# Sparse attention stage: one order of work per engine from a list scheduler, and another order of tiles

### Which function is being tuned?

```python
def dsa_attend(q, iq, iw, qpos, k, v, ik, topk):
    s = jnp.einsum('bqhd,bsd->bqhs', iq.astype(F32), ik.astype(F32)) * (IDX_DH ** -0.5)
    index_score = jnp.einsum('bqh,bqhs->bqs', iw.astype(F32), jax.nn.relu(s))
    limit = (qpos // CHUNK + 1) * CHUNK
    ...
    index_score = jnp.where(admissible[None], index_score, NEG)
    _, idx = lax.top_k(index_score, topk)          # topk = 256
    ...
    p = jax.nn.softmax(logits, axis=-1)
    return jnp.einsum('bqhk,bqkhd->bqhd', p, vg.astype(F32)).astype(q.dtype)

x = post_norm(x, jnp.einsum('btm,md->btd', mixed, w_out), 1.0 + gt2, 1.0, ln2_g, ln2_b)
```

### What was edited?

`third_order()` and `rounds()` go. `third_tasks()` writes every step as a task with an engine, an assumed cost and lag in nanoseconds, the tasks that it needs, and a wished time in units of tiles; `third_schedule()` simulates the five engines and gives each its own order (TensorE's fixes the turns of the PSUM pairs). The order of tiles becomes 1, 3, 16, 2, 15, 4, 14, 5, ... 10, 9, 0. The loads of the sample's keys and values are separate tasks, the key buffer has three copies instead of two, and the junk outputs of the counts have two copies each instead of one, with the wait on the second-last count. The scale-and-add of a norm (`affine`) is a task of its own and no longer tied to the next tile's constants; the stores of a tile are two tasks. Operations and their shapes stay as they are. Cut:

```diff
-def rounds(streams):
-...
-TILES = [1, 3, 5, 7, 9, 11, 13, 15, 16, 14, 12, 10, 8, 6, 4, 2, 0]
+TILES = [1, 3, 16, 2, 15, 4, 14, 5, 13, 6, 12, 7, 11, 8, 10, 9, 0]
...
+NKR = 3
+LAG = {"PE": 340, "ACT": 240, "DVE": 230, "POOL": 150, "SP": 2500}
+PIPE = {"X": 0.0, "S": 1.2, "A": 3.5}
+
+
+def third_tasks():
...
+    def task(engine, key, cost, when, needs=(), lag=0, pair=None):
+        tasks[key] = (engine, cost, when, [n for n in needs if n is not None], lag or LAG[engine], pair)
+
+    xs = [(t, ci, i) for t in TILES for ci in range(len(key_chunks(t))) for i in range(4)]
+    xno = {x: k for k, x in enumerate(xs)}
+    for k, x in enumerate(xs):
+        t, ci, i = x
+        r, n = rank[t], key_chunks(t)[ci][1]
+        ch = len(key_chunks(t))
+        when = r + PIPE["X"] + (4 * ci + i + 0.5) / (4.0 * ch)
+        back = lambda d: xs[k - d] if k >= d else None
+        task("PE", ("X",) + x, (0.65 if t < 16 else 0.8) * n, when,
+             [("X",) + back(1) if k else None, ("il", r) if (ci, i) == (0, 0) else None, ("M", TILES[r - 3]) if (ci, i) == (0, 0) and r >= 3 else None,
+              ("ik", ci) if t == 16 and i == 0 and ci < 4 else None], pair=("R",) + x)
+        task("ACT" if k % 2 else "DVE", ("R",) + x, 65 + (1.68 if k % 2 else 2.09) * n, when,
+             [("X",) + x, ("D",) + back(3) if k >= 3 else None])
+        task("PE", ("D",) + x, 1.18 * n, when,
+             [("R",) + x, ("D",) + back(1) if k else None, ("I",) + back(1)[:2] if i == 0 and k >= 4 else None,
+              ("G", r) if (ci, i) == (0, 0) else None])
...
+        if t >= 2:
+            task("DVE", ("B", t), 1300 + 1.15 * nk, s, [("NEG", t) if t < 16 else done])
+            for k in range(NIT):
+                w = s + 2.0 * (k + 0.5) / NIT
+                task("ACT", ("A", t, k), 400 + 0.83 * na, w, [("H", t, k - 1) if k else ("B", t)])
+                task("DVE", ("C", t, k), 220 + 1.04 * (nk - na), w, [("H", t, k - 1) if k else ("B", t)])
+                task("POOL", ("H", t, k), 1250, w, [("A", t, k), ("C", t, k)])
...
+        task("SP", ("sk", sn), 3000, w, [("Q", g - NKR) if sn >= NKR else None])
+        task("SP", ("sv", sn), 3000, w, [("V", g - 3) if sn >= 3 else None])
...
+        task("PE", ("Q", g), 940 if kind == "k" else 1880, w, [("Q", g - 1) if g else None] + more, pair=("E", g))
+        task("ACT", ("E", g), 930, w, [("Q", g), ("V", g - 4) if g >= 4 else None])
+        task("PE", ("V", g), 470 if kind == "k" else 1880, w,
+             [("E", g), ("V", g - 1) if g else None, ("F", TILES[r - 1]) if n == 0 and r else None, ("sv", n - 1) if kind == "s" else None])
...
+            task("POOL", ("L", t), 4850, w + 0.5, [("N", t), ("ln",), ("sx", u) if i >= 2 else None])
...
+def third_schedule():
+
+    units, tasks = third_tasks()
+    done, free = {}, {"PE": 0, "ACT": 0, "DVE": 0, "POOL": 0, "SP": 0}
+    out = {e: [] for e in free}
+    waiting = {e: [] for e in free}
+    for k in tasks:
+        waiting[tasks[k][0]].append(k)
+    for e in waiting:
+        waiting[e].sort(key=lambda k: tasks[k][2])
+    turns = []
+    left = len(tasks)
+    while left:
+        best = None
+        for e in free:
+            pick = None
+            seen = 0
+            for k in waiting[e]:
+                engine, cost, when, needs, lag, pair = tasks[k]
+                seen += 1
+                if seen > 150:
+                    break
+                if any(n in tasks and n not in done for n in needs):
+                    continue
+                start = max([free[e]] + [done[n] for n in needs if n in tasks])
+                if pair is not None and len(turns) >= 2:
+                    if turns[-2] not in done:
+                        continue
+                    start = max(start, done[turns[-2]])
+                if pick is None or start < pick[0] - 1:
+                    pick = (start, k)
+                    if start <= free[e]:
+                        break
+            if pick is not None and (best is None or pick[0] < best[0]):
+                best = (pick[0], e, pick[1])
+        assert best is not None
+        start, e, k = best
+        engine, cost, when, needs, lag, pair = tasks[k]
+        free[e] = start + cost
+        done[k] = start + cost + lag
+        if pair is not None:
+            turns.append(pair)
+        waiting[e].remove(k)
+        out[e].append(k)
+        left -= 1
+    return units, out
...
-    units, order = third_order()
+    units, order = third_schedule()
...
-        KR = [sb("KR%d" % i, [128, 2, 2, 4, 128], BF16) for i in range(2)]
+        KR = [sb("KR%d" % i, [128, 2, 2, 4, 128], BF16) for i in range(NKR)]
...
-        JA = sb("JA", [128, 1056], BF16)
-        JD = sb("JD", [128, 1056], BF16)
+        JA = [sb("JA%d" % i, [128, 1040], BF16) for i in range(2)]
+        JD = [sb("JD%d" % i, [128, 1040], BF16) for i in range(2)]
...
-        def sload(e, s):
+        def kload(e, s):
 
             b, g = s // 4, s % 4
-            if s >= 2:
-                e.wait_ge(*at("c_l", first[16] + 1 + s - 2))
+            if s >= NKR:
+                e.wait_ge(*at("c_l", first[16] + 1 + s - NKR))
             for u in range(2):
-                e.dma_start(out=KR[s % 2][:, u].rearrange("p j q n -> p (j q n)"), in_=c.CTS[8 * b + 2 * g + u]).then_inc(*hit("c_sk%d" % (s % 2), (s, u), 16))
+                e.dma_start(out=KR[s % NKR][:, u].rearrange("p j q n -> p (j q n)"), in_=c.CTS[8 * b + 2 * g + u]).then_inc(
+                    *hit("c_sk%d" % (s % NKR), (s, u), 16))
+
+        def vload(e, s):
+
+            b, g = s // 4, s % 4
             if s >= 3:
                 e.wait_ge(*at("c_v", first[16] + 1 + s - 3))
+            else:
+                e.wait_ge(*at("c_one", 0))
...
-                    if i >= 2:
-                        weigh(x - 2)
-                    elif x >= 2 and ci > 0:
-                        weigh(x - 2)
-                elif k == "Xe":
-                    t = st[1]
-                    x = xno[(t, len(key_chunks(t)) - 1, 3)]
-                    weigh(x - 1)
-                    weigh(x)
+                elif k == "D":
+                    weigh(xno[st[1:]])
...
-                elif k == "bk":
+                    e.activation(out=R[x % 3][:, :, 0:n], in_=P[turn[("X",) + st[1:]] % 2][:, :, 0:n], func=AF.Relu, scale=0.125).then_inc(*hit("c_ra", x))
+                elif k == "A":
                     t, kk = st[1:]
                     r = rank[t]
                     na = nkeys(t) // 2
                     e.wait_ge(*(at("c_th", (t, kk)) if kk else at("c_b0", t)))
-                    after(e, "c_ca")
-                    e.activation(out=JA[:, 0:na], in_=I[r % 3][:, 0:na], func=AF.Sign, scale=-1.0, bias=BS[r % 3][:, 3:4],
+                    j = junk[("A", t, kk)]
+                    if j >= 2:
+                        e.wait_ge(*at("c_ca", junk_at["A", j - 2]))
+                    e.activation(out=JA[j % 2][:, 0:na], in_=I[r % 3][:, 0:na], func=AF.Sign, scale=-1.0, bias=BS[r % 3][:, 3:4],
...
-                elif k == "F" and wno[st[1]] >= 1:
-                    normalise(e, wno[st[1]] - 1)
+                elif k == "N":
+                    normalise(e, wno[st[1]])
...
+                elif k == "L":
+                    affine(e, wno[st[1]])
...
-            if i >= 1:
-                affine(e, i - 1)
```

More of the change, by code:

```diff
@@ L1288, in third_order @@
[L1288 to L1310, removed]
@@ L1311, in third_order @@
-    return units, order
+    tasks = {}
+    def task(engine, key, cost, when, needs=(), lag=0, pair=None):
[16 more added lines that the diff above has]
+              ("G", r) if (ci, i) == (0, 0) else None])
+        if i == 3:
+            task("DVE", ("I", t, ci), 70 + 1.06 * n, when, [("D",) + x, ("M", TILES[r - 3]) if ci == 0 and r >= 3 else None])
@@ new lines, in third_tasks @@
+    for r, t in enumerate(TILES):
+        nk, na = nkeys(t), nkeys(t) // 2
+        s = r + PIPE["S"]
+        u = TILES[r - 2] if r >= 2 else None
+        ch = len(key_chunks(t))
+        done = ("I", t, ch - 1)
+        if r >= 2:
+            task("SP", ("il", r), 750, r - 1.2, [("X", u, len(key_chunks(u)) - 1, 3), ("G", r - 2)])
+            task("POOL", ("G", r), 1900, r - 0.5, [("il", r), ("D", u, len(key_chunks(u)) - 1, 3)])
+        if t < 16:
+            task("POOL", ("NEG", t), 150, s, [done])
+        if t >= 2:
[5 more added lines that the diff above has]
+                task("POOL", ("H", t, k), 1250, w, [("A", t, k), ("C", t, k)])
+        task("DVE", ("M", t), 150 + 0.55 * nk, s + 2.0, [("H", t, NIT - 1) if t >= 2 else ("NEG", t), ("Q", last[u]) if r >= 2 else None])
+        if t == 16:
+            task("POOL", ("MQ", t), 1800, s + 2.0, [("M", t)])
+        if r >= 0:
+            task("SP", ("q", r), 750, r + PIPE["A"] - 0.5, [("Q", last[u]) if r >= 2 else None])
@@ new lines, in third_tasks @@
+    for ci in range(4):
+        task("SP", ("ik", ci), 3000, rank[16] + 0.2 * ci - 0.8, [("X", 16, ci - 2, 3) if ci >= 2 else None])
```

(147 more changed lines are left out.)

38 lines of the change are left out of this document (10 added, 28 removed).

### What did one profiled run look like?

The page is one execution under the profiler, slowest core; times in us unless marked ns, Lnnn a source line. Parts: engine busy times, 40 slices in busy tenths (PEclk is TensorE's granted clock), DMA queues, the critical chain, the costliest instruction groups (busy, mean ns, idle before and its releaser), DMA issues.

```text
span 2532.4 us, 41913 instructions; the slowest of 8 cores (2489.8 to 2532.4 us)
## 1 busy us (share of the span) xinstructions
PE 1920.7 (76%) x13091; PEld 928.6 (37%) x13091; DVE 993.8 (39%) x1856; ACT 925.6 (37%) x1571; POOL 899.7 (36%) x1498
## 2 busy tenths in 40 slices
PE   1999999997288888725667676666644399999997
PEld 1544444443144444401222223432212155444443
DVE  0311251114144444426677665246532222252134
ACT  1221241112044444416576776356643221231111
POOL 2001251114355557525444433134453200152015
PEclk9988899998599999955787877687766699999998
DMA  9566449874667769361211124721011656434402
GB/s 172 97 113 98 86 125 146 144 136 152 148 154 178 187 169 178 86 132 38 59 40 53 41 61 92 150 48 43 32 47 63 162 101 113 84 125 105 75 17 100
DMA packets 215077, 262.91 MB, mean 104 GB/s; under 512 B 119871, under 2 KB 148292, under 8 KB 213582
## 3 DMA queue, kind: packets, MB, share of 16 engines
q0 software_dynamic: 54896, 112.75, 28.2%
q1 hardware_dynamic: 159966, 147.48, 19.5%
HBM read 302.65 MB, written 76.56 MB: 150 GB/s over the span
## 4 chain that ended last, share of the span: by engine, by line
PE 51%; issue 11%; POOL 10%; DVE 9%; DMA 8%; ACT 6%; SPq 4%; DVEq 0%; POOLq 0%; ACTq 0%
PE p_pA L653 13%; PE p_pB L659 13%; PE p_pY L705 8%; PE p_Gb L923 6%; PE p_P L1628 3%; DMA s_BIG<-w_condP 2%; DMA s_XR<-xin 2%; ACT s_JA L1647 2%; PE p_P L1561 1%; ACT s_E L1654 1%; SPq L1483 1%; POOL s_XO L397 1%; POOL s_T L1852 1%; POOL s_BS L1813 1%; POOL s_T L395 1%
## 5 line engine op out<-in xcount | busy, mean ns | idle before, releaser
L705 PE MATMUL p_pY<-s_WD,s_H 128*128 128x512 bf16 x1496 | 338.8, 389 | 15.8 <-DVE s_T L574 12.4
L558 DVE TENSOR_TENSOR s_H<-s_S,p_pB 128x512 bf16<-128x512 f32 (+1 forms) x220 | 133.5, 608 | 547.6 <-PE p_pB L659 529.9
L488 ACT ACTIVATE s_S<-p_pA 128x512 f32<-128x512 f32 (+1 forms) x220 | 117.2, 534 | 538.1 <-PE p_pA L653 538.1
L1724 DVE TENSOR_SCALAR_CACHE_REDUCE s_JD<-s_I,s_BS 128x256 bf16<-128x256 f32 (+14 forms) x270 | 235.9, 874 | 159.3 <-POOL s_BS L1818 150.1
L1647 ACT ACTIVATE s_JA<-s_I,s_BS 128x256 bf16<-128x256 f32 (+14 forms) x270 | 222.1, 822 | 146.0 <-POOL s_BS L1818 98.4
L705 PEld LDWEIGHTS p_pY<-s_WD,s_H 128*128 128x128 bf16 x1496 | 148.2, 100 | 198.3 <-issue 51.6
L1654 ACT ACTIVATE s_E<-p_P 128x1024 bf16<-128x1024 f32 x153 | 155.3, 1015 | 174.0 <-PE p_P L1565 110.5
L1561 PE MATMUL p_P<-s_NB,s_M 128*128 128x512 bf16 x272 | 109.3, 493 | 131.4 <-DVE s_M L1738 41.7
L653 PE MATMUL p_pA<-s_BIG 128*128 128x512 bf16 (+1 forms) x880 | 193.7, 367 | 8.1 <-ACT s_BIG L465 3.1
L659 PE MATMUL p_pB<-s_BIG 128*128 128x512 bf16 (+1 forms) x880 | 189.6, 361 | 0.0
L653 PE MATMUL p_pA<-s_xmT,s_RING 128*128 128x512 bf16 (+1 forms) x880 | 181.4, 349 | 6.1 <-ACT s_xmT L465 4.3
(11 more groups left out here) (203 smaller groups left out, 3015.6 us busy)
## 6 DMA issues: line engine op xcount, KB each, us to landing
s_BIG<-f1gu POOLq DMA_DIRECT2D x44, 512.0 KB, 8.5
s_RING<-f2gu POOLq DMA_DIRECT2D x44, 512.0 KB, 6.1
s_BIG<-w_condP POOLq DMA_DIRECT2D x36, 512.0 KB, 10.4
ct_scratch<-s_PO SPq DMA_DIRECT2D x40, 256.0 KB, 2.7
s_XR<-xin SPq DMA_DIRECT2D x17, 512.0 KB, 8.3
n_scratch<-s_NB SPq DMA_DIRECT2D x34, 256.0 KB, 2.2
xs_scratch<-s_XO SPq DMA_DIRECT2D x17, 512.0 KB, 3.7
s_TAB<-k_rtab SPq DMA_DIRECT2D x17, 512.0 KB, 6.5
```

The costliest lines, as they stand in the source:

```text
L488: e.activation(out=S[m % 2][:, 0:sn], in_=pA[m % 2][:, 0:sn], func=AF.Silu).then_inc(*hit(s + "_s", m))
L558: e.tensor_tensor(out=H[:, st[2], s0:s0 + sn], in0=S[m % 2][:, 0:sn], in1=pB[m % 2][:, 0:sn], op=ALU.mult).then_inc(*hit(s + "_h", m))
L705: ins = e.matmul(pY[half][:, :], lhsT=H[:, f, l0:l0 + 128], rhs=WD[:, f, half * 512:(half + 1) * 512], start=(f == 0), stop=(f == NFC - 1))
L1724: e.tensor_scalar(out=JD[:, 0:nk - na], in0=I[r % 3][:, na:nk], scalar1=BS[r % 3][:, 3:4], scalar2=None, op0=ALU.is_gt, op1=ALU.add, accum ...
```

### How fast was the old version?

| | us |
|---|---|
| median of 3 runs | 2515.79 (2511.24 to 2612.97) |
| the profiled execution | 2533.77 |
| its span (slowest core, core 4) | 2532.4 |
| spans of the 8 cores | 2489.8 to 2532.4 |

### What did the forecast say?

It took order in one list, not a full engine, as the bound: ScalarE's 501 us at 72 to 75% busy plus some 75 us give a stage of about 760, 145 less than 905; predicted 2372 us, between 2295 and 2460.

### Faster or slower?

| | before | after |
|---|---|---|
| time, median of 4 runs | 2518.55 us | 2386.68 us |
| third stage, median of the 8 cores | 887.6 us | 751.8 us |
| third stage, least and most of the 8 cores | 882.6 to 891.7 us | 748.0 to 756.6 us |

A forecast was written before the change was run, and what follows sets the result against it.

The forecast's parts named there:

- a small tile beside each large one: Third stage: pairing small with large tiles covers one's latency with the other's work; no size of its own given.
- the sample early beside large searches: Third stage: sample's attention, ScalarE 39% and VectorE 33% busy over 115 us, moves beside large tiles' searches; no separate gain given.
- engines that run ahead on their own: Third stage: each engine runs ahead on its own instead of all walking one list; no separate gain given.
- the best stretch of before: Third stage before, large tiles side by side: ScalarE 67% and VectorE 72% busy (141 and 151 of 210 us).
- The 75 us: Third stage: ramp and the drain behind tiles 9 and 0 stay, together some 75 us beyond their work.
- The 36 us of wait for the sample's keys: Sample's attention, third stage before: TensorE waits 36 us in all for the sample's keys.
- The way to the other side: Third stage: in-order queues stall, ScalarE busy only half; stage 1000 us, kernel about 2610 us; chance of slower 0.05.

### Why was the prediction right, and where it was not?

The kernel became 5.2% faster (2518.55 to 2386.68 us, ratio 0.948, interval 0.945 to 0.952). The prediction was 2372 us with a range of 2295 to 2460. **The main cause is the planned order of work, in which each engine has an order of its own.** All of the change but the order of tiles took 110 of the 136 us off the third stage. With TensorE's order untouched and only the instructions of ScalarE, VectorE and GpSimd sorted back to one place per step, the stage grew from 751.8 to 852.1 us, and so gave back 100 of the 136 us.

What bounds the stage. The prediction said order, not any engine, since TensorE was busy 537, ScalarE 501 and VectorE 485 of 905 us. That was right: the busy times of ScalarE and VectorE are the same after (498 and 477 us on the same core) and the stage is 136 us shorter. The Trainium skill says the same of such a picture (Perfetto Trace Analysis, Roofline: matmul and HBM utilization both low means bound by stalls and dependencies). By that rule the trace of before agrees: its matmuls are busy 59% of the stage, ScalarE 55%, and the DMA engines moved a mean of 63 GB/s in it.

What the path was. On ScalarE, VectorE and GpSimd a waiting instruction holds up all that stand behind it. The Trainium skill states that ScalarE, VectorE and GpSimd are strict first-in first-out (Perfetto Trace Analysis, Tensor Engine Instruction); these traces agree, since at the same work a changed place in the queue alone is worth 106 us. Before, the exponential had its place right behind its logits, and ScalarE lost 174 us there; it loses 64 us after. With relu, exponential, residual and the norm's constants alone set back beside their matmuls, the exponential waited 41 us longer on core 3, GpSimd stood 57 us longer for the norm, and ScalarE's counts of the threshold search, which that edit did not name, waited 100 us longer for their thresholds; the stage grew by 106 us. With the search alone set back to one place (both counts and the threshold where the first count stands), the stage grew by 69 us, and GpSimd stood 108 us longer for counts. So the exponential's place is a part of the path and not all of it: setting it back returned 41 of the 110 us by which its waits had shrunk, and the norm on GpSimd had a share that no run separates.

Where it was wrong. The prediction named three levers as one: a small tile beside each large one, the sample early beside large searches, and engines that run ahead on their own. It put the tiles first, so that "one's latency is covered by the other's work". The new order of tiles alone, under the one list, gave 2535.8 us: 0.6% slower than before (interval 0.3% to 0.8%), with the exponential's waits unchanged at 177 us. The scheduler, with the buffers and the split loads that come with it but the old order of tiles, gave 2417.05 us, a ratio of 0.958 and a stage of 778 us. So the tiles are worth 26 us of the 136, and only once the engines have their own orders. A likely reason, argued and not tested: under the one list a step of a small tile still stands in every engine's queue behind a step of the large one beside it. The Trainium skill says that interleaving regimes in which different engines are the busiest may help (Perfetto Trace Analysis, Optimization Strategy). Here the interleaving of tiles by itself cost 16 us of stage and paid 26 us with the planned orders, so it paid only with those.

The terms of the sum. The prediction divided ScalarE's 501 us by 72 to 75% busy, which it called a little above the best stretch of before, and added 75 us that the start and the end take beyond their work: 760 us for what was 905 with some margin around the stage. It measured 762 us on core 4 with the same kind of margin, and 751.8 us without it in the median of the cores. The 75 us were met (32 us of ScalarE's idle time in the first 50 us, 43 in the last 122), though these two stretches did not stay as they were: before they held 141 us of it. The busy share was not met. Outside these two stretches ScalarE was 68% busy (402 of 590 us), 72% in the best 400 us, and two stretches of the kernel before already had 71 and 72%. The sum came out because it divided all 501 us by its share, also the 96 us of work that fall into the start and the end, whose idle time the 75 us already held. That these two errors cancel is luck. The kernel came out 15 us above the forecast, mostly because the stage shrank by 136 us over the cores and not by 145, and what follows it grew by 7. The 36 us of wait for the sample's keys were named and not summed; they fell to 0.8 us. A third key buffer alone did not do that (33 us left, and the kernel 0.3% slower with all the buffers of the change).

The way to the other side, orders spoiled by costs assumed at TensorE's full speed, did not come about: with a granted clock of 0.61 to 0.84 in the stage ScalarE was 65% busy over it (498 of 762 us on core 4), not 50%. (The prediction gave 0.52 to 0.74 for the clock before; the best stretch had 0.81.)

What stays open. The sorted-back orders were made from a plan that was fitted without that bond; a plan made under it could do better than 852 us, so 100 us is an upper bound for what separate orders are worth over one planned list. The rest, 36 us between the 888 us stage of before and those 852 us, is what planned times, tile order, split loads and freed norm steps bring together under one place per step. Why the two halves of the setting back, 106 and 69 us, make only 100 us together was not settled.

### What carries over to other kernels?

When several engines each are 50 to 60% busy and wait for each other, look at what stands behind a waiting instruction in its own queue: a reader of PSUM belongs where its matmul will have ended, not where it begins, with other ready work ahead of it. Plan each engine's order separately, by estimated durations, and only then balance large and small tiles; the balance alone moved the time by 0.6% the wrong way here. Add up all the waits of a loop that goes through three engines, not only the one that an edit is aimed at: steps placed too early on ScalarE and GpSimd (41 and 57 us of longer waits at their own heads) came with 100 us of longer waits for thresholds that neither step touches.

### What did the runs show of the hardware?

TensorE's granted clock rose in the stage together with its busy share: on core 3 from a mean of 0.71 over 890 us, 61% busy, to 0.77 over 759 us, 67% busy, with all 4798 matmuls recorded in both. Such a mean mixes the clock's two levels, 1.2 and 2.4 GHz (0.5 and 1). Its busy time for the same matmuls fell from 540 to 506 us, though the change touches no shape. The lowest of the five stretches shown of the kernel after (core 4) is the sample's attention, full of small matmuls: 0.61, with TensorE busy 76 of 95 us. TensorE was not the bound of the stage, so how much of the gain comes from this clock is not shown.
